# First stage of a hybrid attention/state-space layer: PSUM buffers, load order and the path of k

## The diff under test

PSUM, order and the path of k.

Q's PSUM tile gets two buffers. The latents and the Gram row share one bank (psC is psS), so each waits for the other's eviction; within a step TensorE now does the Gram row first, then q, k and v, then the latents, and ScalarE evicts the latents one step later. Ktm is padded to 128 columns a head and transposed by DMA on SyncE's queue, ahead of Qtm; VectorE multiplies rows 0 to 63 of KT by the norm weight in place, two steps later. Three tiles of x are loaded ahead of wA, the fourth behind it; the loads of wuq and wukv wait for wA, and those of x 5 to 7 for the tile four earlier. In VectorE's code the Gram eviction moves ahead of the reductions of q and k.

```diff
-                Ktm = [sb2(f"Ktm{i}", [128, 8, 96], BF16) for i in range(2)]
-                psQ = ps2("psQ", [128, 1024])
+                Ktm = [sb2(f"Ktm{i}", [128, 8, 128], BF16) for i in range(2)]
+                psQ = [ps2(f"psQ{i}", [128, 1024]) for i in range(2)]
...
-                psC = ps2("psC", [128, 512])
                 psS = ps2("psS", [128, 512])
-                ps_tk = ps2("ps_tk", [128, 1024], BF16)
+                psC = psS
...
                 def pool_set():
-                    issue_x(0)
-                    issue_x(1)
+                    for t in range(3):
+                        issue_x(t)
                     for dc in range(8):
                         G.dma_start(out=wA[:, dc, 0:416], ...
+                    issue_x(3)
                     G.dma_start(out=wA[:, :, 416:432], ...
-                    issue_x(2)
-                    issue_x(3)
+                    pool_const()
+                    G.wait_ge(d_wA, 144)
                     G.dma_start(out=wuq[:], ...
                     G.dma_start(out=wukv[:], ...
-                    for t in range(4, NXB):
+                    issue_x(4)
+                    for t in range(5, NXB):
+                        G.wait_ge(d_xb[t - 4], 16)
                         issue_x(t)
...
                             Y.wait_ge(v_qn, t + 1)
+                            Y.wait_ge(v_Kn, t + 1)
+                            Y.wait_ge(g_Kr, t + 1)
+                            Y.dma_start_transpose(out=KT[:, :, tk(t)], in_=Ktm[t % 2][:].rearrange("p h d -> p (h d)")).then_inc(d_KT[t % 2], 16)
                             Y.wait_ge(g_Qr, t + 1)
                             Y.dma_start_transpose(out=QT[:, :, tk(t)], ...
...
                 def pe1():                      # Gram of tile s-1 now first in the step
                         if 0 <= t < NT:
+                            T.wait_ge(a_sqc, 3 * (t // 4) + min(3, t % 4 + 1))
                             if t > 0:
                                 T.wait_ge(v_kd, t)
...                                              # then q, k, v of tile s-5
-                            if t > 0:
-                                T.wait_ge(v_qn, t)
+                            if t >= 2:
+                                T.wait_ge(v_qn, t - 1)
...                                              # then the latents, psC
                             if n > 0:
                                 T.wait_ge(a_sqc, n)
+                            if s > 0:
+                                T.wait_ge(v_kd, min(s, NT))
+                            if j == 0 and g > 0:
+                                T.wait_ge(v_A3, g)
...
-                            for h in range(8):
-                                ins = T.transpose(ps_tk[0:96, tk(h)], Ktm[t % 2][:, h, :], ident_b[:])
-                            ins.then_inc(p_Kt, 1)
...
                 def act1():                     # latent evictions first in the step
-                        g, j = divmod(s, 4)
-                        if g < NG and j < 3:
+                        g, j = divmod(s - 1, 4)
+                        if 0 <= g < NG and j < 3:
                             A.wait_ge(p_C, 3 * g + j + 1)
...
-                            A.mul(KT[:, :, tk(t)], ps_tk[0:96, :].rearrange("p (h k) -> p h k", k=128), gqk[0:96, :]).then_inc(a_KT, 1)
...
                 def dve1():                     # Gram eviction and statistics first, then the reductions of q and k
...
                             if t >= 2:
-                                V.wait_ge(p_Kt, t - 1)
+                                V.wait_ge(d_KT[t % 2], 16 * (t // 2))
                             V.tensor_tensor(Ktm[t % 2][:, :, 0:64], ...
+                        t = s - 7
+                        if 0 <= t < NT:
+                            V.wait_ge(d_KT[t % 2], 16 * (t // 2 + 1))
+                            V.tensor_scalar(KT[0:64, :, tk(t)], KT[0:64, :, tk(t)], gqk[0:64, :], None, ALU.mult).then_inc(v_KT, 1)
```

More of the change, by code:

```diff
@@ L105, in build_nc @@
         d_wBz, d_wBd, d_wBx, g_wB, v_diag = sem("d_wBz"), sem("d_wBd"), sem("d_wBx"), sem("g_wB"), sem("v_diag")
-        d_QT, a_KT, v_mixE, a_rx, g_dtx = [sem("d_QT0"), sem("d_QT1")], sem("a_KT"), sem("v_mixE"), sem("a_rx"), sem("g_dtx")
+        d_QT, v_KT, v_mixE, a_rx, g_dtx = [sem("d_QT0"), sem("d_QT1")], sem("v_KT"), sem("v_mixE"), sem("a_rx"), sem("g_dtx")
         rxs = sb("rxs", [128, NT, 3])
@@ L113, in build_nc @@
             QT = sbp("QT", [128, 8, S], BF16)
-            KT = sbp("KT", [96, 8, S], BF16)
+            KT = sbp("KT", [128, 8, S], BF16)
             Vt = sbp("Vt", [128, NT, 8, 65], BF16)
@@ L168, in build_nc @@
                                                                       sem("v_ss"), sem("a_ssr"), sem("v_rqk"))
-                v_Kn, v_qn, g_Kr, g_Qr, p_Kt, p_Qt, g_ones = (sem("v_Kn"), sem("v_qn"), sem("g_Kr"), sem("g_Qr"), sem("p_Kt"),
-                                                              sem("p_Qt"), sem("g_ones"))
+                v_Kn, v_qn, g_Kr, g_Qr, g_ones = (sem("v_Kn"), sem("v_qn"), sem("g_Kr"), sem("g_Qr"), sem("g_ones"))
+                d_KT = [sem("d_KT0"), sem("d_KT1")]
                 NG = 4
@@ L231, in pe1 @@
                     for s in range(NT + 8):
[L232 to L237, removed]
-                            if t > 0:
-                                T.wait_ge(v_qn, t)
[L240 to L252, removed]
-                        g, j = divmod(s, 4)
-                        if g < NG and j < 3:
[L255 to L265, removed]
+                        g, j = divmod(s, 4)
                         t = s - 1
                         if 0 <= t < NT:
+                            T.wait_ge(a_sqc, 3 * (t // 4) + min(3, t % 4 + 1))
                             if t > 0:
@@ L286, in pe1 @@
                             ins.then_inc(p_sts, 1)
-                        t = s - 7
+                        t = s - 5
                         if 0 <= t < NT:
-                            T.wait_ge(v_Kn, t + 1)
-                            T.wait_ge(g_Kr, t + 1)
-                            if t > 0:
-                                T.wait_ge(a_KT, t)
-                            for h in range(8):
-                                ins = T.transpose(ps_tk[0:96, tk(h)], Ktm[t % 2][:, h, :], ident_b[:])
-                            ins.then_inc(p_Kt, 1)
+                            c_ = cT[t // 4 % 2]
+                            if t == 0:
+                                T.wait_ge(v_wq, 3)
+                            T.wait_ge(a_cT, 3 * (t // 4 + 1))
+                            if t >= 2:
+                                T.wait_ge(v_qn, t - 1)
+                            for (lo, hi) in ((0, 512), (512, 768)):
+                                for c in range(2):
+                                    ins = T.matmul(psQ[t % 2][:, lo:hi], lhsT=c_[:, c, tk(t % 4)], rhs=wuq[:, c, lo:hi], start=c == 0, stop=c == 1)
+                            ins.then_inc(p_Q, 1)
+                            wkv = wukv[:].rearrange("p (h d) -> p h d", d=128)
+                            if t > 0:
+                                T.wait_ge(v_Kn, t)
+                            T.matmul(psK[:].rearrange("p (h d) -> p h d", d=64), lhsT=c_[:, 2, tk(t % 4)], rhs=wkv[:, :, 0:64],
+                                     start=True, stop=True).then_inc(p_K, 1)
+                            if t > 0:
+                                T.wait_ge(a_V, t)
+                            T.matmul(psV[:].rearrange("p (h d) -> p h d", d=64), lhsT=c_[:, 2, tk(t % 4)], rhs=wkv[:, :, 64:128],
+                                     start=True, stop=True).then_inc(p_V, 1)
@@ new lines, in pe1 @@
+                        if g < NG and j < 3:
+                            if s == 0:
+                                T.wait_ge(v_wA, 8)
+                            if j == 0:
+                                for q in range(4):
+                                    hT_ready(T, 4 * g + q)
+                            n = 3 * g + j
+                            if n > 0:
+                                T.wait_ge(a_sqc, n)
+                            if s > 0:
+                                T.wait_ge(v_kd, min(s, NT))
+                            if j == 0 and g > 0:
+                                T.wait_ge(v_A3, g)
+                            for dc in range(8):
+                                ins = T.matmul(psC[:], lhsT=wA[:, dc, tk(j)], rhs=hT[:, dc, g * 512:(g + 1) * 512], start=dc == 0, stop=dc == 7)
+                            ins.then_inc(p_C, 1)
@@ L318, in act1 @@
                             A.activation(sqc[g % 2][:, j, :], psC[:], AF.Square, scale=(256 if j < 2 else 128) ** -0.5).then_inc(a_sqc, 1)
+                        g, j = divmod(s, 4)
+                        t = s - 5
+                        if 0 <= t < NT:
+                            A.wait_ge(p_Q, t + 1)
+                            if t > 0:
+                                A.wait_ge(v_redq, t)
```

(46 more changed lines are left out.)

## The program it belongs to

```python
h = rms_norm(x, ln_mix_g)
proj = h @ w_in                       # c_q (256), c_kv (128), k_pe (32), then the state-space group
q  = (rms_norm(c_q, q_a_norm_g) @ w_uq).reshape(b, s, 8, 96)
kv = (rms_norm(c_kv, kv_a_norm_g) @ w_ukv).reshape(b, s, 8, 64 + 64)
k_nope, v = jnp.split(kv, [64], axis=-1)
k = concatenate([k_nope, broadcast(k_pe)], axis=-1)
q, k = rms_norm(q, q_norm_g), rms_norm(k, k_norm_g)     # per head
q, k = rope on the last 32 of 96
# softmax attention over all 2048 keys, state-space scans, output projection, MLP follow
```

## Where the time went without the edit

| what | before |
|---|---|
| median time | 1337.27 us |
| profiled execution: time, span of its slowest core | 1336.5 us, 1335.4 us |
| first stage, to the first attention matmul | 183.85 us |
| first latent matmul | 40.19 us |
| first q matmul | 58.05 us |
| TensorE busy, granted clock, 100 to 125 us | 16.69 us, 0.77 |
| the same, 150 to 175 us | 12.44 us, 0.66 |
| VectorE busy, 150 to 175 us | 14.14 us |
| KT eviction on ScalarE | 16 x 1103 ns |
| latent evictions on ScalarE, copy and square | 586 and 604 ns |
| transpose of x on SyncE | 7.8 us to landing (median of 10, to 60 us) |

### Profiler output for the unedited kernel

One profiled execution on the slowest core, in us unless ns is written; L12 is line 12 of the kernel. 1 busy time (PEld: TensorE's weight loads), 2 busy tenths in 40 slices (PEclk: granted clock), 3 DMA queues, 4 the chain that ended last, 5 costly groups with the idle time before them and its releaser, 6 DMA issues.

```text
span 1335.4 us, 23971 instructions; the slowest of 8 cores (1324.1 to 1335.4 us)
## 1 busy us (share of the span) xinstructions
PE 1088.6 (82%) x7706; PEld 544.4 (41%) x7706; DVE 520.4 (39%) x860; ACT 600.2 (45%) x1285; POOL 383.0 (29%) x477
## 2 busy tenths in 40 slices
PE   0566569869999979997874327979999999999998
PEld 0333334434444434445772113434444444444443
DVE  2155541440202022232786663533261542614426
ACT  0245479859898923214894444641202112021120
POOL 5245543540000010001455440023315234152240
PEclk9977779979898989998996558989999999999999
DMA  9643212400000000003000006442123221232006
GB/s 140 93 70 65 41 24 26 72 1 2 1 2 1 2 0 1 0 1 64 2 2 1 1 0 158 127 94 33 32 32 49 47 32 32 33 56 39 1 0 252
DMA packets 59862, 54.57 MB, mean 41 GB/s; under 512 B 36832, under 2 KB 47328, under 8 KB 59744
## 3 DMA queue, kind: packets, MB, share of 16 engines
q0 software_dynamic: 20912, 27.76, 13.4%
q1 hardware_dynamic: 38832, 25.28, 7.5%
HBM read 64.01 MB, written 8.39 MB: 54 GB/s over the span
## 4 chain that ended last, share of the span: by engine, by line
PE 67%; DVE 9%; ACT 8%; issue 7%; DMA 4%; POOL 4%; DVEq 0%; ACTq 0%; SPq 0%; POOLq 0%
PE p_psU L1190 17%; PE p_psD L1202 17%; PE p_ps_o L518 8%; PE p_ps_l L508 8%; PE p_psX L702 4%; PE p_psC L693 3%; PE p_psC L264 2%; PE p_psZ L669 2%; ACT s_PT L560 2%; DMA s_hT<-s_xb 2%; POOL s_yg L1045 2%; DVE s_x L1131 1%; PE p_psQ L242 1%; ACT s_scr L1114 1%; DVE s_attn L596 1%
## 5 line engine op out<-in xcount | busy, mean ns | idle before, releaser
L1220 DVE TENSOR_TENSOR s_x<-s_x,p_psD 128x512 f32<-128x512 f32 x256 | 175.7, 687 | 269.9 <-PE p_psD L1202 269.6
L560 ACT ACTIVATE s_PT<-p_ps_l 128x512 bf16<-128x512 f32 x512 | 254.6, 889 | 26.6 <-PE p_ps_l L508 24.1
L1211 ACT ACTIVATE s_rl<-p_psU 128x512 bf16<-128x512 f32 x128 | 76.4, 597 | 343.9 <-PE p_psU L1190 339.9
L1190 PE MATMUL p_psU<-s_hT,s_wup 128*128 128x512 bf16 x1024 | 224.5, 382 | 1.6 <-DVE s_hT L1126 1.6
L1202 PE MATMUL p_psD<-s_wdn,s_actT 128*128 128x512 bf16 x1024 | 222.3, 379 | 0.0
L508 PE MATMUL p_ps_l<-s_QT,s_KT 96*128 96x512 bf16 x512 | 199.1, 393 | 2.9 <-DMA s_QT<-s_Qtm 2.9
L1177 POOL TENSOR_TENSOR s_actT<-s_rl 128x512 bf16<-128x512 bf16 x128 | 132.9, 1039 | 121.7 <-ACT s_rl L1211 116.8
L518 PEld LDWEIGHTS p_ps_o<-s_Vt,s_PT 128*128 128x128 bf16 x2048 | 102.9, 99 | 133.0 <-issue 129.2
L518 PE MATMUL p_ps_o<-s_Vt,s_PT 128*128 128x65 bf16 x2048 | 148.7, 196 | 4.1 <-ACT s_PT L560 1.5
L1190 PEld LDWEIGHTS p_psU<-s_hT,s_wup 128*128 128x128 bf16 x1024 | 100.6, 98 | 124.2 <-issue 4.8
L1202 PEld LDWEIGHTS p_psD<-s_wdn,s_actT 128*128 128x128 bf16 x1024 | 100.3, 98 | 120.8
(11 more groups left out here) (214 smaller groups left out, 1461.3 us busy)
## 6 DMA issues: line engine op xcount, KB each, us to landing
s_xt<-x SPq DMA_DIRECT2D x16, 512.0 KB, 3.6
s_wup<-w_up POOLq DMA_DIRECT2D x8, 1024.0 KB, 8.8
s_wdn<-w_dn POOLq DMA_DIRECT2D x8, 1024.0 KB, 8.2
out<-s_x SPq DMA_DIRECT2D x16, 512.0 KB, 2.7
s_xb<-x POOLq DMA_DIRECT2D x16, 256.0 KB, 9.4
s_wB<-w_in POOLq DMA_DIRECT2D x8, 256.0 KB, 11.7
s_wo<-w_out POOLq DMA_DIRECT2D x8, 256.0 KB, 7.4
s_wB<-w_in POOLq DMA_DIRECT2D x8, 128.0 KB, 6.3
```

What stands on the lines that cost most here:

```text
L560: A.activation(PT[i % NPT][:], ps_l[i % NPL][:], AF.Exp, scale=96 ** -0.5).then_inc(a_E, 1)
L1190: ins = T.matmul(psU[iu % 4][:], lhsT=wup[sl][:, dc, tk(fc)], rhs=hT[:, dc, tb * 512:(tb + 1) * 512], start=dc == 0, stop=dc == 7)
L1211: A.activation(rl[iu % 2][:], psU[iu % 4][:], AF.Relu).then_inc(a_rl, 1)
L1220: V.tensor_tensor(x1[:, t, cs], x1[:, t, cs], psD[n % 4][:], ALU.add).then_inc(v_acc, 1)
```

## Forecast, written ahead of the run

The prediction took a ring through all engines to pace the first 184 us, with VectorE pacing once q had two buffers. Its terms, 7 + 6 + 4 - 1 = 16 us saved, gave 1321 us, range 1306 to 1333.

## Timing with the edit

The edit hardly moved the run time (-0.27%).

The kernel with the change takes 1334.74 us, against 1337.84 us for the kernel before on the same chip: ratio 0.9973, 95% interval 0.9964 to 0.9981. That is 3.1 us, where 16 were forecast. The medians are over all executions, the ratios and intervals over those in which no group of cores fell into a slower state. The profiled execution of after took 1335.19 us, and the span of its slowest core (core 5) was 1334.1 us.

What follows compares the result with a forecast made beforehand.

Steps and rivals of the forecast that it cites:

- the head: Start of the first stage: deferring wuq and x 4 to 7 starts the latents sooner; counted as 4 us saved.
- the middle: Steps with latents: 7.5 us each expected where they took 6 to 10 before; some 6 us saved.
- the last tiles and the end: 5 tiles without latents save about 7 us at 5 us each; K's transpose and the last multiply cost 1 us.
- 1.2 us for the two evictions: Steps with latents: the Gram row waits for both evictions because of the shared bank, a cost of 1.2 us.
- the ring of 6.4 us: End of the first stage: waits through all engines set 6.4 us a tile; two q buffers take 2.3 us out.
- the 8 us by which the first latents were to start sooner: Head: deferred loads start latents perhaps 8 us sooner; the second group needs the same bytes, so 4 us counted.
- VectorE's pace of 5 us: Tiles without latents: with q's ring broken, VectorE including KT's multiply sets the pace, 5 us a tile.
- The 1 us booked at the end: End of the stage: K's transpose ahead of QT's 3.06 us and the last multiply cost 1 us.
- VectorE's added multiply: First stage: the in-place multiply of KT adds to VectorE's pace, estimated at 0.3 to 1.1 us a tile.
- k's ring: First stage: K's single bank keeps a shorter ring, k's matmul and its square, hidden behind VectorE's reduction of q.
- The forecast's own way to end slower: Shared bank serialises latents, eviction and Gram, 16 more transposes hold SyncE's queue; 12 latent steps lose 2 us each: 1346 us.

## Afterwards

### Why the prediction was wrong

It named the right direction and missed the size: 1321 us, 16 us saved, and 3.1 were measured, outside the range of 1306 to 1333. In the mean of the eight cores, the head, forecast 4 us sooner, came 3.3 later; the middle, forecast 6 us shorter, was 1 us shorter; the last tiles and the end, forecast 6 us shorter in all, were 3.3 shorter. Behind the start of the attention nothing changed (1151.5 us a core before, 1152.4 after).

**The main cause is the shared bank.** The latents and the Gram row share one bank of PSUM, the memory that TensorE writes its results to. With the latents given a PSUM bank of their own, and the change otherwise as it is, the kernel took 1327.7 us against 1338.1 of the kernel before (0.9918), where the whole change gave 0.9973: the sharing costs 0.55%, 7.4 us of the 13 that are missing. In the mean of the cores the first q came 3.6 us sooner by that bank, and the way from the first q to the twelfth was 4.7 us shorter.

The Gram row waits 25.7 us for ScalarE's square of the latents in the shared bank, in twelve steps, 2.1 us each. The prediction did book this wait, at 1.2 us for the two evictions. It missed that ScalarE reaches the eviction only behind the square root and v of the tile before; in one step the latents were there at 124.4 us and were evicted from 126.0. That closes a ring of 6.6 us through TensorE, ScalarE and VectorE, about as long as the ring of 6.4 us that q's second buffer was to break. With one q buffer put back, the way from the first q to the twelfth took 81.4 us, and 82.5 with two: the buffer gained nothing there. PSUM — Partial Sum Buffer, a page of the Trainium skill, gives 8 banks of 2 KiB a partition (section "Specifications (TRN2)"); by that the changed kernel's tiles are estimated to fill seven, two buffers of q counting four. The run with a bank of its own for the latents agrees: the eighth was free.

**The head, forecast 4 us sooner, came 3.3 us later** (first q at 55.5 and 58.8 us, means of the eight cores). The step that failed was that 4 us, half of the 8 us by which the first latents were to start sooner, carry over. They started 13 us sooner, and none of it carried over. But in one bank, latents, eviction, Gram row and Gram eviction take 7.0 us a step, and with the old loads put back the way from the first latents to the fourth took 23.2 us, against 13.0 before; with the new loads the fourth then also waits for the transpose of x 7. So the load order is no small term: with the old loads the changed kernel is 0.9% slower, since the lead that the loads give is what the shared bank eats. Whether x 4 to 7 were held back too long is not shown: with their loads put ahead of the weights of q, k and v, x 4 landed only 1 us sooner, and the kernel got 0.5% slower, because VectorE scales those weights ahead of its first Gram eviction, and the second latents wait for it.

**The middle, forecast 6 us shorter, was 1 us shorter** (83.5 and 82.5 us from the first q to the twelfth). The eight steps with latents there (from one q to the next) came as forecast or better: 58.1 us instead of 65.4 in the mean of the cores, 6.6 to 7.3 us each on the profiled core but for one of 8.9. What failed is that the three steps without latents were in no term: they rose from 18.1 to 24.4 us (on the profiled core one went from 104.80 to 112.49). The trace gives the reason: the statistics of a group now stand ahead of q in TensorE's order and wait for VectorE, 16.2 us in four steps, and two buffers can't run ahead over that. No run moved the statistics alone, so how much of the 6.3 us is theirs is not shown. With a bank of their own for the latents the eight steps took 48.6 us and the three 29.1: of what that bank frees, the three steps take half back.

**The last tiles, forecast 7 us shorter with 1 us lost at the end, gave 3.3** (39.7 and 36.4 us from the twelfth q to the attention). VectorE's pace of 5 us was right: 5.07 us were measured. With one q buffer put back the pace was 6.4 us, and the second buffer was worth 2.7 us here. By the trace, the rest of the forecast was lost to a tile that waited for a transpose of q, behind GpSimd's work on the statistics of the last group: VectorE waited 2.9 us for it. No run tried that.

**k's path was booked as a cost and was a gain.** With k back on TensorE and ScalarE the changed kernel reached the attention 4.5 us later, since ScalarE's 1.1 us a tile then stood in the ring; in time the two kernels (1.0016 and 0.9973 of the kernel before) are barely apart by their intervals. The 1 us booked at the end was about right, 0.8 us. VectorE's added multiply, which the prediction put into VectorE's pace, is not the limit of the middle: without it, and with ScalarE's in its place, the middle took 88.2 us, with it 82.5, and there VectorE itself waited 11.5 us for ScalarE's square of q.

**In the old step order the second buffer did not pay.** With the old step order, a bank for the latents, the new loads and k through DMA, the ratio was 1.0002: q's wait of 38.9 us became one of 38.2 us at k's single buffer. The prediction had seen k's ring, and took it for a shorter one that hides behind VectorE. But VectorE scales k 0.6 us behind q, so where the latents stand behind k on TensorE, k's buffer holds the same ring. The new order with the same bank, loads and path of k gave 0.9918. So the step order was no part of the loss: with a bank for the latents it is worth 0.8%, and 10.8 us at the start of the attention. No run gave k a second buffer.

The forecast's own way to end slower, the shared bank serialising latents, eviction and Gram, was the mechanism that took the largest part of the gain; it was given as a reason for 1346 us instead of one for half of the sum.

What stays open: the fourth latents waited 11.8 us for x's transposes even with a bank of their own, and no run showed why these take SyncE's queue up to 9.7 us each among the loads.

### What to carry to other kernels

When a buffer is doubled, add up the new waits of all instructions behind it on the same engine, since each engine here went through its code in order: 39.0 us of waiting at q and 4.3 at the statistics became 57.3 us at the Gram row, the statistics and k. Two results in one PSUM bank tie the engines that evict them into one ring, so look first for a free bank: the same step order gave 0.9918 with one and 0.9973 without. And an earlier start of a stage is worth only what its next wait lets through; read the second and the fourth group's start, not the first.

### What the runs showed of the hardware

VectorE's in-place multiply of KT (64x1024 bf16) and GpSimd slowed each other. The multiply took 469 to 943 ns on the profiled core, inside the forecast's estimate of 0.3 to 1.1 us. In the changed kernel's timeline the multiply at 105.33 and GpSimd's tensor_tensor at 105.78 lie over one another:

```profile
97.37 0.47 DVE L388 TENSOR_SCALAR s_KT<-s_KT,s_gqk 64x1024 bf16<-64x1024 bf16 x1
...
105.33 0.76 DVE L388 TENSOR_SCALAR s_KT<-s_KT,s_gqk 64x1024 bf16<-64x1024 bf16 x1
...
105.78 0.91 POOL L447 TENSOR_TENSOR s_qtmp<-s_qr,s_tq 128x256 f32<-128x256 f32 x1
```

The groups of instructions give that GpSimd instruction 820 ns in the mean, and 731 ns in the kernel with k back on TensorE, which has no such multiply. The mean of 820 ns mixes two cases. Over the eight cores of the changed kernel, this instruction took 904 to 917 ns the 68 times that it began while the multiply ran, and 721 to 739 ns the other 60 times. The GpSimd instruction ahead of it, of the same shape, took 721 to 737 ns the 64 times that it began first and the multiply came over it: the one that began later was slowed. The multiply took 471 ns in the mean of the 32 times without GpSimd beside it, and 728 ns in the mean of the 96 with. GPSIMD Engine Reference, a page of the Trainium skill, says that GpSimd shares its SBUF interfaces with VectorE, with contention when VectorE's instruction runs in a two-port mode or has two SBUF inputs (section "1. Specifications"); these times agree with such contention, though no run here shows in which mode the multiply ran.
